# Seating 127 tokens instead of 128 in the expert rounds of a two-block model

## The chip, the cores and the metric

The kernel runs on one core of one Trainium2 chip. The metric is device time in microseconds (us), a median over runs. Lower is better. A core has TensorE (PE; its weight loads are listed apart as PEld), VectorE (DVE), ScalarE (ACT), GpSimd (POOL) and SyncE (SP), each with its own instruction stream; they meet at semaphores. Here SP issues nearly all weight transfers.

## The reference, cut to what matters

One token sequence of 256 tokens, width 1024, goes through a hybrid block (state-space, dilated attention and pooling branches, then a feed-forward layer) and through a second model of two layers. The last layer's feed-forward part is a mixture of eight experts with two chosen per token; the change lies there.

```
def moe_swiglu(h, router_w, router_b, wg, wu, wd):
    logits = (h @ router_w).astype(jnp.float32) + router_b.astype(jnp.float32)
    top_val, top_idx = lax.top_k(logits, TOP_K)           # TOP_K = 2, 8 experts
    top_w = jax.nn.softmax(top_val, axis=-1)
    gates = jnp.sum(jax.nn.one_hot(top_idx, N_EXPERTS) * top_w[..., None], axis=-2)
    out = jnp.zeros_like(h)
    for e in range(N_EXPERTS):
        out = out + gates[..., e:e + 1] * swiglu(h, wg[e], wu[e], wd[e])
    return out
```

`swiglu` multiplies by a gate and an up matrix (1024 x 3584 each), forms silu(gate) * up, and multiplies by a down matrix (3584 x 1024). All inputs are float32.

## The kernel before, in words

Everything ahead of the mixture is a fixed list of weight chunks: SP brings each into a ring of three slots, and a chunk goes out when TensorE has released the slot of the chunk three before (`lin_done`). At a few places other transfers are put into the same queue. One is the filler copy at L527: it copies rows of an expert's weights, as finite numbers, into those blocks of the DRAM tensor `expert_rows` that no round may come to write (1024 rows), just ahead of the weights of stage `gate_b`, which the matmuls at L1300 read.

**Router.** TensorE makes the logits (L1530). VectorE then picks two experts for each token, TensorE ranks each expert's tokens by triangular matmuls (L1537 to L1541), and VectorE turns ranks into numbers in a chain of small instructions, most of them waiting on VectorE's own counter (`settle`). `slot_of` holds, for each token and each round, rank - 1 - 128 * pass; a round's selection matrix is one where that equals a seat number. `rounds` gets the number of rounds (8, or 16 if any expert has more than 128 tokens) and, for each token, the rows of `expert_rows` from which its two results are fetched at the end. The counter `vector2` then lets all engines read the number of rounds and enter the rounds' loop.

**A round** treats one expert and up to 128 seated tokens. Its 44 MB of weights come in 42 halves of 1 MB (28 of gate and up, 14 of down), issued by SP (L547) into seven places; a half's place is free again when VectorE has read it (`low_ready`). float32 products are made as three products of a rounded 4-byte form (float32r, "rounded" below): each operand is split into a high part, the value rounded, and a low part, the rest. ScalarE casts the half to `w_high` (L2324), VectorE subtracts to get `w_low` (L3374), and TensorE multiplies. The stationary operand is a tile of the seated tokens, 128 contracted rows by 128 seats (`tokens_hl`, or `hidden_hl` in the down product), the moving operand 512 columns of the weights: per half four pairs of matmuls on `w_high` (high and low part of the tokens, L1588) and four on `w_low` (L1593), 12 in all, each with a weight load of its own.

The hidden tile silu(gate) * up comes out with seats on the partitions. TensorE transposes it in pieces of 128x128 against an identity matrix (`turn_hidden`, L1559), ScalarE casts four such pieces at once from PSUM to the high part (L2336), VectorE subtracts to the low part (L3388). Seven times a round. Within a round the next tokens are fetched, transposed (L1572) and modulated, and the previous output is written to `expert_rows`.

What sets the order: each engine runs its own instruction list; for a half m, ScalarE waits for the landing and for the release of `w_high`'s buffer by TensorE, VectorE for ScalarE, and TensorE for both, in program order. If the number of rounds is over 8, SP issues all experts' weights a second time.

Of the kernel before, what the change touches and what calls it, by code (L numbers as in the profile page):

```python
# [14 lines left out]
P = 128  # L15
# [7 lines left out]
S = 256  # L23
# [9 lines left out]
LEVELS = (1, 2, 4, 8, 16, 32)  # L33
F_EXPERT = 3584
EXPERTS = 8
ROUNDS = TT * EXPERTS


def alibi_slopes(n):
# [279 lines left out]
def build(nc, w, consts_dram, const_at, out, scratch):  # L319
    with ExitStack() as ctx:  # L320
# [49 lines left out]
        tokens_hl = split_sb("tokens_hl", 2, KT, P)  # L370
        hidden_hl = split_sb("hidden_hl", 2, F_EXPERT // P, P)
        h_split = h_high, h_low
        assert 5 * HALF + 2 * (KT + F_EXPERT // P) * P <= HIGHS * PART + 2 * SLAB + XN
        ps = ctx.enter_context(nc.psum_tensor("ps", [P, 8, 512], F32))
        A = alloc_views(arena_t)
# [116 lines left out]
        def _(sp):  # L492
# [13 lines left out]
            for i, (pieces, kt, n, _) in enumerate(plan.chunks):  # L506
                if i >= RING:
                    sp.wait_ge(lin_done, plan.chunks[i - RING][3])
                else:
                    sp.wait_ge(sem("slab_used"), (4, 8, 10)[i])  # L510
                if i == 2 * RING + 1:
                    sp.dma_start(consts[:, n_early:n_const], consts_dram[:, n_early:n_const]).then_inc(rows_in, 16)
                    for name in SPREAD:
                        sp.dma_start(spr(name), w[name].broadcast_to([P, SPREAD[name][1]])).then_inc(rows_in, 16)
                    sp.dma_start(router[:], w["moe_router_w_2"][0].rearrange("(k p) e -> p k e", p=P)
                                 ).then_inc(rows_in, 16)
                if i == plan.stage["ffn"][0] + RING:
                    for at, name in ((LRU_A, "lru_gate_a_w_2"), (LRU_X, "lru_gate_x_w_2")):
                        sp.dma_start(A(at, KT, P), w[name][0].rearrange("n i j -> i n j")).then_inc(sem("tables_in"), 16)
                for name, stage in (("dist", "v"), ("pool", "pool_mix")):  # L520
                    if i == plan.stage[stage][0]:
                        first, end, at = TABLES[name]
                        a, b = const_at[first][0], const_at[end][0]
                        sp.wait_ge(sem("line_out"), 16)
                        sp.dma_start(A(at, b - a), consts_dram[:, a:b]).then_inc(sem("tables_in"), 16)
                if i == plan.stage["gate_b"][0]:
                    sp.dma_start(expert_rows[(EXPERTS + 1) * P:, :], moe_down[0, 0:EXPERTS * P, :]  # L527
                                 ).then_inc(sem("rows_moved"), 16)
                if i == plan.stage["qkv_b"][0]:
# [17 lines left out]
                sp.dma_start(landing(m).rearrange("p (k n) -> p k n", n=src.shape[2]), src  # L547
                             ).then_inc(half_landed[half_at(m)], 16)

            def expert_weights(before, e, from_half=0):  # L550

                for m in range(from_half, E_STEPS):
                    sp.wait_ge(sem("low_ready"), e * E_STEPS + (before * E_STEPS + m - HALVES + 1))
                    expert_half(e, m)

            for m in range(2 * RING):
# [2 lines left out]
                expert_half(0, m)  # L559
            sp.wait_ge(sem("routed"), 1)  # L560
            expert_half(0, 2 * RING)
            expert_weights(0, 0, HALVES)
            with sp.Fori(1, EXPERTS) as e:
                expert_weights(0, e)
            sp.wait_ge(sem("vector2"), 6)
            more = sp.value_load(rounds[0:1, 1:2], min_val=0, max_val=EXPERTS)
            with sp.If(more > 0):
                with sp.Fori(0, EXPERTS) as e:
                    expert_weights(EXPERTS, e)
            sp.end_ifs()  # L570

            for t in range(TT):
# [98 lines left out]
        def _(pe):  # L671
# [883 lines left out]
            def turn_hidden(i, f):  # L1555

                pe.wait_ge(sem("moe_hidden"), i * GU + (f + 1))
                for j in range(4):
                    mm = pe.transpose(ps[:, 6 + f % 2, j * P:(j + 1) * P], hidden[:, f % 2, j * P:(j + 1) * P], ident)  # L1559
                mm.then_inc(sem("hidden_turned"), 1)  # L1560

            def number_tokens():
# [17 lines left out]
            with pe.Fori(0, n_rounds) as i:  # L1580
                def split_product(m, n, banks, acts, k0, k_tiles, start, stop):
# [3 lines left out]
                    for h, bank in enumerate(banks):  # L1585
                        for k in range(k_tiles):
                            for x_ in range(2):
                                pe.matmul(ps[:, bank, :], acts[:, x_, k0 + k, :], high[:, k, h * 512:(h + 1) * 512],  # L1588
                                          start=(start and k + x_ == 0), stop=False)
                    pe.wait_ge(sem("low_ready"), i * E_STEPS + (m + 1))  # L1590
                    for h, bank in enumerate(banks):
                        for k in range(k_tiles):
                            mm = pe.matmul(ps[:, bank, :], acts[:, 0, k0 + k, :], low[:, k, h * 512:(h + 1) * 512],  # L1593
                                           start=False, stop=(stop and k == k_tiles - 1))
                    return mm

# [32 lines left out]
        def _(act):  # L1629
# [687 lines left out]
            with act.Fori(0, n_rounds) as i:  # L2317
                for m in range(E_STEPS):
# [14 lines left out]
                    if m >= 10 and m % 4 == 2 and m < 10 + 4 * GU:  # L2333
                        c = (m - 10) // 4
                        act.wait_ge(sem("hidden_turned"), i * GU + (c + 1))
                        nc.scalar.copy(hidden_hl[:, 0, 4 * c:4 * c + 4, :].rearrange("p a b -> p (a b)"), ps[:, 6 + c % 2, :]  # L2336
                                       ).then_inc(sem("hidden_copied"), 1)
                    if 33 <= m < 37:
                        modulated(i + 3, m - 33)
# [14 lines left out]
        def _(dve):  # L2354
# [928 lines left out]
            ranks = ps[:, 1, 0:16].rearrange("p (t e) -> p t e", t=2)  # L3283
            tt(lg, ranks, mask, ALU.mult)
            L.settle()
            for r in range(TT):
                ts(slot_of[:, :, r * EXPERTS:(r + 1) * EXPERTS], lg, -1.0 - P * r, ALU.add)
            L.settle()
            select = A(ESEL, TT, P)

# [6 lines left out]

            build_selection(0).then_inc(sem("selected"), 1)
            dve.wait_ge(sem("routed"), 3)
            L(V.tensor_reduce(best[:, 0:1], ps[:, 7, 0:8], AX.X, ALU.max))  # L3300
            L.settle()
            ts(best[:, 1:2], best[:, 0:1], P + 0.5, ALU.is_gt, 1.0 * EXPERTS, ALU.mult)
            L.settle()
            ts(best[:, 0:1], best[:, 1:2], 1.0 * EXPERTS, ALU.add)
            L.settle()
            copy(rounds[:, 0:2], best)
            over = A(MO + 64, TT, EXPERTS)
            ts(over, lg, P + 0.5, ALU.is_gt, 1.0 * (EXPERTS - 1) * P, ALU.mult)
            L.settle()
            tt(over, over, lg, ALU.add)  # L3310
            L.settle()
# [45 lines left out]
            with dve.Fori(0, n_rounds) as i:  # L3357
# [9 lines left out]
                for m in range(E_STEPS):  # L3367
# [16 lines left out]
                    if m >= 10 and m % 4 == 2 and m < 10 + 4 * GU:  # L3384
                        f = (m - 10) // 4
                        dve.wait_ge(sem("hidden_copied"), i * GU + (f + 1))
                        high, low = (hidden_hl[:, j, 4 * f:4 * f + 4, :].rearrange("p a b -> p (a b)") for j in range(2))
                        V.tensor_tensor(low, ps[:, 6 + f % 2, :], high.bitcast(F32), ALU.subtract)  # L3388
                    if 33 <= m < 37:
                        ins = modulate(i + 3, (m - 29,))  # L3390
                        if m == 36:
# [57 lines left out]
```

## Time and profile before

| | |
|---|---|
| median of 3 runs | 2215.63 us (2211.79 to 2216.18) |
| the profiled execution's own time: its span, first to last instruction | 2210.3 us |
| TensorE matmuls, busy | 2130.1 us (96%) |
| TensorE weight loads, busy | 1807.9 us (82%) |
| VectorE, busy | 1730.5 us (78%) |
| ScalarE, busy | 1345.5 us (61%) |
| moved by DMA | 621.27 MB, 281 GB/s on average |
| mean granted TensorE clock | 0.990 |

Busy shares are means over the whole span. Matmuls overlap in the profile: the record of one lasts longer than the step to the next, since it includes the way through the array. So steps are taken from starts. The chain of waits is followed back from the last instruction, and gives each stretch of time to the work that was on it.

### The profile page before, as it was taken

Reading aid. Unit: us, or ns where it says so; the run is one execution under the profiler, and the core shown is the slowest. Engines: PE = TensorE matmul, PEld = TensorE weight load, DVE = VectorE, ACT = ScalarE, POOL = GpSimd, SP = SyncE. Lnnn points to the kernel's source line nnn. Section 1 sums busy time; section 2 is a strip of 40 time slices with the busy share of each in tenths; the row PEclk is TensorE's granted clock in tenths of the full one; section 3 lists DMA queues with packets and bytes.
Section 4 is the critical chain, followed back from the end, with each engine's and each line's share of the span. In section 5 each row is a group of like instructions: output and inputs, shape, how many; then the busy total and the mean of one; then the engine's idle time right before and its main releaser. Section 6 shows DMA issues by size and latency. Waiting matters only on the chain.

```text
span 2210.3 us, 30651 instructions
## 1 busy us (share of the span) xinstructions
PE 2130.1 (96%) x11803; PEld 1807.9 (82%) x11803; DVE 1730.5 (78%) x1691; ACT 1345.5 (61%) x1445; POOL 106.9 (5%) x138
## 2 busy tenths in 40 slices
PE   7999999999999999999999999999999999999995
PEld 6877897789878695998897788888888888888884
DVE  7567667777764764677889888988988888988996
ACT  4754445565434423443684678777777777777874
POOL 2000000000010010101000000000000000000000
PEclk9999999999999999999999999999999999999998
DMA  8854654557876312777765899999999999999994
GB/s 316 290 191 170 222 191 157 181 200 258 299 247 247 134 67 77 272 253 287 246 224 187 296 380 373 393 365 391 363 390 375 383 366 388 378 378 390 368 388 164
DMA packets 249520, 621.27 MB, mean 281 GB/s; under 512 B 13722, under 2 KB 22293, under 8 KB 249366
## 3 DMA queue, kind: packets, MB, share of 16 engines
q1 hardware_dynamic: 229524, 530.29, 65.8%
q0 software_dynamic: 16864, 81.86, 10.4%
q10 hardware_dynamic: 3042, 7.87, 0.9%
q8 instruction: 63, 1.03, 0.2%
q14 instruction: 27, 0.22, 0.0%
HBM read 611.60 MB, written 12.58 MB: 282 GB/s over the span
## 4 chain that ended last, share of the span: by engine, by line
PE 82%; DVE 10%; ACT 3%; DMA 2%; issue 2%; ACTq 0%; POOL 0%; DVEq 0%; POOLq 0%
PE ps L1588 27%; PE ps L1593 14%; PE ps L723 13%; PE ps L769 9%; PE ps L750 6%; DVE ring_low L2359 2%; DVE ada L2368 2%; DVE arena L2368 2%; PE ps L825 2%; ACT arena L1634 1%; DVE arena L2359 1%; PE ps L1559 1%; PE ps L1377 1%; ACT part_high L1637 1%; DMA arena<-in_w_ada 1%
## 5 line engine op out<-in xcount | busy, mean ns | idle before, releaser
L3374 DVE TENSOR_TENSOR w_low<-ring,w_high 128x2048 fp32r<-128x2048 f32 x288 | 655.5, 2288 | 87.3 <-PE ps L1593 66.6
L2324 ACT CAST w_high<-ring 128x2048 fp32r<-128x2048 f32 x288 | 549.1, 1910 | 175.5 <-PE ps L1593 156.5
L1637 ACT CAST part_high<-ring 128x1024 fp32r<-128x1024 f32 x287 | 296.6, 1048 | 282.0 <-PE ps L769 115.0
L1588 PE MATMUL ps<-w_high,tokens_hl 128*128 128x512 f32 x1792 | 449.3, 393 | 2.0 <-ACT w_high L2324 2.0
L2359 DVE TENSOR_TENSOR ring_low<-ring,part_high 128x1024 fp32r<-128x1024 f32 x287 | 341.3, 1218 | 138.3 <-ACT part_high L1637 136.4
L1588 PEld LDWEIGHTS ps<-w_high,tokens_hl 128*128 128x128 f32 x1792 | 334.4, 188 | 70.5 <-ACT w_high L2324 2.2
L769 PE MATMUL ps<-part_high,arena_split 128*128 128x512 f32 x752 | 237.4, 396 | 6.2 <-issue 4.2
L1593 PE MATMUL ps<-w_low,tokens_hl 128*128 128x512 f32 x896 | 240.2, 390 | 0.1
L1588 PE MATMUL ps<-w_high,hidden_hl 128*128 128x512 f32 x896 | 224.0, 392 | 0.0
L1593 PEld LDWEIGHTS ps<-w_low,tokens_hl 128*128 128x128 f32 x896 | 168.3, 188 | 36.3 <-DVE w_low L3374 0.6
L1588 PEld LDWEIGHTS ps<-w_high,hidden_hl 128*128 128x128 f32 x896 | 166.4, 188 | 33.6
L2368 DVE SCALAR_TENSOR_TENSOR ada<-slab,small,ada 128x1536 f32<-128x1536 f32 (+1 forms) x88 | 156.9, 1783 | 35.8 <-DMA slab<-in_ada_w 18.2
L769 PEld LDWEIGHTS ps<-part_high,arena_split 128*128 128x128 f32 x752 | 140.0, 188 | 42.6 <-issue 11.0
L723 PE MATMUL ps<-h_high,part_high 128*128 128x256 f32 x1120 | 160.4, 286 | 6.3 <-ACT h_high L1637 5.1
L723 PE MATMUL ps<-h_high,ring_low 128*128 128x256 f32 x1120 | 158.1, 284 | 2.9 <-DVE ring_low L2359 2.8
L723 PE MATMUL ps<-h_low,part_high 128*128 128x256 f32 x1120 | 156.9, 283 | 0.0
L723 PEld LDWEIGHTS ps<-h_high,part_high 128*128 128x128 f32 x1120 | 144.8, 190 | 10.1 <-issue 10.0
L723 PEld LDWEIGHTS ps<-h_high,ring_low 128*128 128x128 f32 x1120 | 145.0, 191 | 4.2 <-DVE ring_low L2359 3.9
L1637 ACT COPY arena<-ps 128x512 f32<-128x512 f32 (+5 forms) x116 | 57.3, 544 | 149.0 <-PE ps L1332 30.6
L769 PE MATMUL ps<-ring_low,arena_split 128*128 128x512 f32 x376 | 147.9, 393 | 0.0
L723 PEld LDWEIGHTS ps<-h_low,part_high 128*128 128x128 f32 x1120 | 144.5, 190 | 0.0
L1593 PE MATMUL ps<-w_low,hidden_hl 128*128 128x512 f32 x448 | 119.9, 389 | 0.0
(303 smaller groups left out, 2427.4 us busy)
## 6 DMA issues: line engine op xcount, KB each, us to landing
ring<-in_moe_w_gate SPq DMA_DIRECT2D x96, 1024.0 KB, 7.7
ring<-in_moe_w_up SPq DMA_DIRECT2D x96, 1024.0 KB, 7.9
ring<-in_moe_w_down SPq DMA_DIRECT2D x96, 1024.0 KB, 7.0
slab<-in_ada_w POOLq DMA_DIRECT2D x64, 768.0 KB, 5.5
ring<-in_w_in SPq DMA_DIRECT2D x19, 2048.0 KB, 7.8
ring<-in_w_ff SPq DMA_DIRECT2D x16, 2048.0 KB, 8.7
hT<-in_moe_w_up SPq DMA_DIRECT2D x16, 1024.0 KB, 7.7
hT<-in_moe_w_gate SPq DMA_DIRECT2D x16, 1024.0 KB, 8.3
```

The source lines that it names most:

```text
L723: mm = pe.matmul(ps[:, bank + j // 2, (j % 2) * S:(j % 2 + 1) * S], w_[y_][:, k - k0, j * P:(j + 1) * P], h_split[x_][:, at + k, :], start ...
L750: mm = pe.matmul(outs[t], h_split[x_][:, k, t * P:(t + 1) * P], w_[y_][:, k - k0, :], start=(x_ + y_ + k == 0), stop=(last and (y_, k) == ...
L769: mm = pe.matmul(ps[:, 4 + 2 * t + h, :], lhs(x_, k)[:, t * P:(t + 1) * P], w_[y_][:, 0, h * 512:(h + 1) * 512], start=(begin and j == 0), ...
L825: mm = pe.matmul(ps[:, bank, i * S:(i + 1) * S], wt[:, k, (2 * j + i) * P:(2 * j + i + 1) * P], rhs[:, k, :], start=(k == 0), stop=(k == K ...
L1377: mm = pe.matmul(ps[:, TU_BANK[b], sl], U[b][:, sl], TTr[:, b, sl], start=True, stop=True)
L1588: pe.matmul(ps[:, bank, :], acts[:, x_, k0 + k, :], high[:, k, h * 512:(h + 1) * 512], start=(start and k + x_ == 0), stop=False)
L1593: mm = pe.matmul(ps[:, bank, :], acts[:, 0, k0 + k, :], low[:, k, h * 512:(h + 1) * 512], start=False, stop=(stop and k == k_tiles - 1))
L1637: L(nc.scalar.copy(o, i), s)
L2324: nc.scalar.copy(high, whole).then_inc(sem("high_ready"), 1)
L2359: L(V.tensor_tensor(o, a, b, op), s)
L2368: L(V.scalar_tensor_tensor(out=o, in0=a, scalar=c, in1=b, op0=op, op1=op2), s)
L3374: V.tensor_tensor(low, whole, high.bitcast(F32), ALU.subtract).then_inc(sem("low_ready"), 1)
```

## The change

A round seats 127 tokens (`SEATS = P - 1`). All matmuls of the split products use a stationary tile of 127 columns and write 127 PSUM partitions; the hidden tile's transposes take 127 rows and stream 127 columns; the two copies of the turned hidden tile write 127 of each 128 columns. Tiles keep their places and their distance of 128. Since 256 tokens need three passes of 127 in the worst case, `PASSES` is 3: `slot_of` has 24 columns, the arithmetic of `rounds` counts passes by two comparisons in place of one, SP's second loop runs `more` times over the experts, and the filler copy covers 2048 rows instead of 1024.

```
+SEATS = P - 1
+PASSES = -(-S // SEATS)
+ROUNDS = PASSES * EXPERTS
...
+        def seated(a):
+            return a.rearrange("p (k n) -> p k n", n=P)[:, :, 0:SEATS]
...
-                    sp.dma_start(expert_rows[(EXPERTS + 1) * P:, :], moe_down[0, 0:EXPERTS * P, :]
+                    sp.dma_start(expert_rows[(EXPERTS + 1) * P:, :], moe_down[0, 0:(PASSES - 1) * EXPERTS * P, :]
...
+            more = sp.value_load(rounds[0:1, 1:2], min_val=0, max_val=PASSES - 1)
             with sp.If(more > 0):
-                with sp.Fori(0, EXPERTS) as e:
-                    expert_weights(EXPERTS, e)
+                with sp.Fori(0, more) as again:
+                    with sp.Fori(0, EXPERTS) as e:
+                        expert_weights(e, earlier=again)
...
-                    mm = pe.transpose(ps[:, 6 + f % 2, j * P:(j + 1) * P], hidden[:, f % 2, j * P:(j + 1) * P], ident)
+                    mm = pe.transpose(ps[:, 6 + f % 2, j * P:j * P + SEATS], hidden[0:SEATS, f % 2, j * P:(j + 1) * P],
+                                      ident[0:SEATS, 0:SEATS])
...
-                                pe.matmul(ps[:, bank, :], acts[:, x_, k0 + k, :], high[:, k, h * 512:(h + 1) * 512],
+                                pe.matmul(ps[0:SEATS, bank, :], acts[:, x_, k0 + k, 0:SEATS], high[:, k, h * 512:(h + 1) * 512],
...
-                            mm = pe.matmul(ps[:, bank, :], acts[:, 0, k0 + k, :], low[:, k, h * 512:(h + 1) * 512],
+                            mm = pe.matmul(ps[0:SEATS, bank, :], acts[:, 0, k0 + k, 0:SEATS], low[:, k, h * 512:(h + 1) * 512],
...
-                        nc.scalar.copy(hidden_hl[:, 0, 4 * c:4 * c + 4, :].rearrange("p a b -> p (a b)"), ps[:, 6 + c % 2, :]
+                        nc.scalar.copy(hidden_hl[:, 0, 4 * c:4 * c + 4, 0:SEATS], seated(ps[:, 6 + c % 2, :])
...
-            for r in range(TT):
-                ts(slot_of[:, :, r * EXPERTS:(r + 1) * EXPERTS], lg, -1.0 - P * r, ALU.add)
+            for r in range(PASSES):
+                ts(slot_of[:, :, r * EXPERTS:(r + 1) * EXPERTS], lg, -1.0 - SEATS * r, ALU.add)
...
-            ts(best[:, 1:2], best[:, 0:1], P + 0.5, ALU.is_gt, 1.0 * EXPERTS, ALU.mult)
+            ts(best[:, 1:2], best[:, 0:1], SEATS + 0.5, ALU.is_gt)
+            ts(over[:, 0, 0:1], best[:, 0:1], 2 * SEATS + 0.5, ALU.is_gt)
             L.settle()
-            ts(best[:, 0:1], best[:, 1:2], 1.0 * EXPERTS, ALU.add)
+            tt(best[:, 1:2], best[:, 1:2], over[:, 0, 0:1], ALU.add)
+            L.settle()
+            ts(best[:, 0:1], best[:, 1:2], 1.0 * EXPERTS, ALU.mult, 1.0 * EXPERTS, ALU.add)
...
-            ts(over, lg, P + 0.5, ALU.is_gt, 1.0 * (EXPERTS - 1) * P, ALU.mult)
+            ts(over, lg, SEATS + 0.5, ALU.is_gt, 1.0 * EXPERTS * P - SEATS, ALU.mult)
+            ts(beyond, lg, 2 * SEATS + 0.5, ALU.is_gt, 1.0 * EXPERTS * P - SEATS, ALU.mult)
+            L.settle()
+            tt(over, over, beyond, ALU.add)
...
-                        V.tensor_tensor(low, ps[:, 6 + f % 2, :], high.bitcast(F32), ALU.subtract)
+                        V.tensor_tensor(low, seated(ps[:, 6 + f % 2, :]), high.bitcast(F32), ALU.subtract)
```

## Rows read from the trace of the kernel before

**Rows 1.** The page, part 4: chain that ended last, by line.

```profile
PE ps L1588 27%; PE ps L1593 14%; PE ps L723 13%; PE ps L769 9%; PE ps L750 6%; DVE ring_low L2359 2%; DVE ada L2368 2%; DVE arena L2368 2%; PE ps L825 2%; ACT arena L1634 1%; DVE arena L2359 1%; PE ps L1559 1%; PE ps L1377 1%; ACT part_high L1637 1%; DMA arena<-in_w_ada 1%
```

**Rows 2.** Stretches of rounds 1 and 2: busy us (instructions) by engine, PEclk, DMA, GB/s.

```profile
1232.80:1354.00 121.20, 121.06 (x544) 99.81 (x545) 109.57 (x70) 93.21 (x64) 2.44 (x1) 0.99 0.99 361
...
1354.00:1473.00 119.00, 119.00 (x545) 98.63 (x544) 106.80 (x67) 91.55 (x63) 2.30 (x1) 1.00 1.03 379
```

**Rows 3.** Waits, rounds 2 to 8: engine, tile, line <- releaser: us, times, longest.

```profile
ACT w_high L2324 <- PE ps L1593: 156.9, 230, 1.3
...
DVE w_low L3374 <- PE ps L1593: 67.7, 118, 1.1
```

**Rows 4.** Groups by shape, TensorE: xcount | busy us, mean ns | idle before.

```profile
L1588 PE MATMUL ps<-w_high,tokens_hl 128*128 128x512 f32 x1792 | 449.3, 393 | 2.0 <-ACT w_high L2324 2.0
...
L1593 PE MATMUL ps<-w_low,tokens_hl 128*128 128x512 f32 x896 | 240.2, 390 | 0.1
...
L1588 PE MATMUL ps<-w_high,hidden_hl 128*128 128x512 f32 x896 | 224.0, 392 | 0.0
...
L1593 PE MATMUL ps<-w_low,hidden_hl 128*128 128x512 f32 x448 | 119.9, 389 | 0.0
```

**Rows 5.** Order in time, TensorE, round 3: start us, length us, instruction, xcount.

```profile
1501.19 1.98 PE L1588 MATMUL ps<-w_high,tokens_hl 128*128 128x512 f32 x8
...
1503.91 1.98 PE L1588 MATMUL ps<-w_high,tokens_hl 128*128 128x512 f32 x8
```

**Rows 6.** Order in time, weight loads behind a transposition: one, and with its successor.

```profile
1314.38 0.19 PEld L1588 LDWEIGHTS ps<-w_high,hidden_hl 128*128 128x128 f32 x1
...
1314.38 0.30 PEld L1588 LDWEIGHTS ps<-w_high,hidden_hl 128*128 128x128 f32 x2
```

**Rows 7.** Order in time, plain 4-byte matmuls on TensorE, with their successors.

```profile
726.96 7.07 PE L825 MATMUL ps<-hT,ring 128*128 128x256 f32 x32
...
733.87 1.88 PE L1261 MATMUL ps<-arena,consts 128*128 128x512 f32 x4
...
757.49 7.03 PE L1300 MATMUL ps<-ring,hT 128*128 128x512 f32 x16
...
764.36 0.60 PE L1332 MATMUL ps<-consts,inverse_t 128*128 128x128 f32 x4
```

**Rows 8.** Order in time, rounded 128x512 matmuls of L769, 24 steps apart.

```profile
1047.78 0.39 PE L769 MATMUL ps<-ring_low,arena_split 128*128 128x512 f32 x1
...
1053.32 0.39 PE L769 MATMUL ps<-ring_low,arena_split 128*128 128x512 f32 x1
```

**Rows 9.** Order in time: a 16-bit weight load and its matmul.

```profile
741.64 0.10 PEld L1280 LDWEIGHTS ps<-arena 128*128 128x128 bf16 x1 [0.33 <-issue]
...
741.67 0.38 PE L1280 MATMUL ps<-arena 128*128 128x512 bf16 x1
```

**Rows 10.** Groups by shape in round 2: VectorE's copy of the hidden tile.

```profile
L3388 DVE TENSOR_TENSOR hidden_hl<-ps,hidden_hl 128x512 fp32r<-128x512 f32 x7 | 4.8, 684 | 0.0
```

**Rows 11.** Order in time, VectorE: the router's arithmetic.

```profile
1224.56 0.25 DVE L2363 TENSOR_SCALAR slot_of<-small 128x16 f32<-128x16 f32 x2
...
1226.10 0.18 DVE L2359 TENSOR_TENSOR arena<-arena,small 128x16 f32<-128x16 f32 x1
...
1226.31 0.18 DVE L2368 SCALAR_TENSOR_TENSOR arena<-consts,arena 128x16 f32<-128x16 f32 x1
```

**Rows 12.** Order in time, TensorE: start of the first round.

```profile
1232.82 3.68 PE L1588 MATMUL ps<-w_high,tokens_hl 128*128 128x512 f32 x8 [1.96 <-ACT w_high L2324]
...
1236.30 1.13 PE L1593 MATMUL ps<-w_low,tokens_hl 128*128 128x512 f32 x4
```

**Rows 13.** Order in time, SP's queue: the issue behind the filler copy.

```profile
695.19 0.58 SPq L536 DMA_DIRECT2D ring<-in_ab_w_in  x1
```

**Rows 14.** DMA issues 690 to 725: xcount, KB each, us to landing.

```profile
expert_rows<-in_moe_w_down SPq DMA_DIRECT2D x1, 16.1
...
ring<-in_ab_w_in SPq DMA_DIRECT2D x1, 2048.0 KB, 22.2
```

More of the change, by code:

```diff
@@ L35 @@
 EXPERTS = 8
-ROUNDS = TT * EXPERTS
+SEATS = P - 1
+PASSES = -(-S // SEATS)
+ROUNDS = PASSES * EXPERTS
 def alibi_slopes(n):
@@ L548, in expert_half, with expert_weights @@
                              ).then_inc(half_landed[half_at(m)], 16)
-            def expert_weights(before, e, from_half=0):
+            def expert_weights(e, from_half=0, earlier=None):
                 for m in range(from_half, E_STEPS):
-                    sp.wait_ge(sem("low_ready"), e * E_STEPS + (before * E_STEPS + m - HALVES + 1))
+                    released = e * E_STEPS + (m - HALVES + 1)
+                    if earlier is not None:
+                        released = (earlier * EXPERTS + e) * E_STEPS + (EXPERTS * E_STEPS + m - HALVES + 1)
+                    sp.wait_ge(sem("low_ready"), released)
                     expert_half(e, m)
@@ L561, in _ @@
             expert_half(0, 2 * RING)
-            expert_weights(0, 0, HALVES)
+            expert_weights(0, HALVES)
             with sp.Fori(1, EXPERTS) as e:
-                expert_weights(0, e)
+                expert_weights(e)
             sp.wait_ge(sem("vector2"), 6)
-            more = sp.value_load(rounds[0:1, 1:2], min_val=0, max_val=EXPERTS)
+            more = sp.value_load(rounds[0:1, 1:2], min_val=0, max_val=PASSES - 1)
             with sp.If(more > 0):
-                with sp.Fori(0, EXPERTS) as e:
-                    expert_weights(EXPERTS, e)
+                with sp.Fori(0, more) as again:
+                    with sp.Fori(0, EXPERTS) as e:
+                        expert_weights(e, earlier=again)
             sp.end_ifs()
@@ L3299, in _ @@
             dve.wait_ge(sem("routed"), 3)
+            over, beyond = (A(MO + 64 + 16 * i, TT, EXPERTS) for i in range(2))
             L(V.tensor_reduce(best[:, 0:1], ps[:, 7, 0:8], AX.X, ALU.max))
             L.settle()
-            ts(best[:, 1:2], best[:, 0:1], P + 0.5, ALU.is_gt, 1.0 * EXPERTS, ALU.mult)
+            ts(best[:, 1:2], best[:, 0:1], SEATS + 0.5, ALU.is_gt)
+            ts(over[:, 0, 0:1], best[:, 0:1], 2 * SEATS + 0.5, ALU.is_gt)
             L.settle()
-            ts(best[:, 0:1], best[:, 1:2], 1.0 * EXPERTS, ALU.add)
+            tt(best[:, 1:2], best[:, 1:2], over[:, 0, 0:1], ALU.add)
+            L.settle()
+            ts(best[:, 0:1], best[:, 1:2], 1.0 * EXPERTS, ALU.mult, 1.0 * EXPERTS, ALU.add)
             L.settle()
             copy(rounds[:, 0:2], best)
-            over = A(MO + 64, TT, EXPERTS)
-            ts(over, lg, P + 0.5, ALU.is_gt, 1.0 * (EXPERTS - 1) * P, ALU.mult)
+            ts(over, lg, SEATS + 0.5, ALU.is_gt, 1.0 * EXPERTS * P - SEATS, ALU.mult)
+            ts(beyond, lg, 2 * SEATS + 0.5, ALU.is_gt, 1.0 * EXPERTS * P - SEATS, ALU.mult)
+            L.settle()
+            tt(over, over, beyond, ALU.add)
             L.settle()
@@ L3386, in _ @@
                         dve.wait_ge(sem("hidden_copied"), i * GU + (f + 1))
-                        high, low = (hidden_hl[:, j, 4 * f:4 * f + 4, :].rearrange("p a b -> p (a b)") for j in range(2))
-                        V.tensor_tensor(low, ps[:, 6 + f % 2, :], high.bitcast(F32), ALU.subtract)
+                        high, low = (hidden_hl[:, j, 4 * f:4 * f + 4, 0:SEATS] for j in range(2))
+                        V.tensor_tensor(low, seated(ps[:, 6 + f % 2, :]), high.bitcast(F32), ALU.subtract)
                     if 33 <= m < 37:
```

## The prediction

> **What bounds the kernel now.** I read the page's chain of waits first: the two lines that hold the expert matmuls, L1588 and L1593, are 41% of the chain that ends last [rows 1]. Then the stretches of the eight expert rounds: the first takes 121.2 us and each later one 119, some 954 us of the 2210.3 us span, and in a steady round TensorE is busy for 119.00 of 119.00 us while VectorE has 106.8 and ScalarE 91.6 [rows 2]. A busy TensorE alone proves little, but the waits point the same way: over seven rounds ScalarE waited 156.9 us for it and VectorE 67.7 us, about 22 and 10 us a round [rows 3]. So the rounds take what their matmuls take, one after the other, and the number that counts is the step from one matmul's start to the next. The groups by shape give the count: 1792 + 896 + 896 + 448 = 4032 matmuls of 128x512, that is 504 in each of 8 rounds [rows 4]. The order in time gives the step: the eight matmuls on the high half and four on the low half begin at 1501.19, the next twelve at 1503.91, so 2.72 / 12 = 226.7 ns [rows 5]. 504 x 226.7 ns = 114.3 us; the remaining 4.7 us of the round are 36 transposes and the token numbering. Every nanosecond of that step is worth 4.03 us.
>
> **The change, part by part.**
>
> *Does the number of rounds move?* The count above is one pass over eight experts. The reference's router, on the reference's own inputs, gives the experts between 53 and 81 of the 512 routings. 81 is under 127 as under 128, so a second pass stays unused and the third is only code: 0 us.
>
> *127 stationary columns, the 4032 matmuls.* Rows, contraction and the 512 moving columns stay. What changes is the weight load (127 columns for 128) and the partitions written. I need what the load costs now. Behind a transposition two loads of L1588 together last 0.30 us and one lasts 0.19, so the second began 0.11 us after the first: one load takes 110 ns [rows 6]. It runs beside the stream of the matmul before it, as the plain rows below show, and that stream is twice as long. A column less makes it 110 x 127/128, 0.9 ns shorter, under that cover: nothing. If that cover were gone, the step would be about 214 + 110 = 324 ns (rival D).
>
> But the step holds a surplus that no row explains. A plain 4-byte matmul of 256 columns steps at (733.87 - 726.96) / 32 = 215.9 ns, and of 512 at (764.36 - 757.49) / 16 = 429.4 ns, both with a 128-column load at each step [rows 7]: the difference, 213.5 ns, is the stream of 256 columns, and 2.4 ns is all that load and change-over leave. The rounded 4-byte form used in the rounds needs half as long per column; 213.5 + 2.4 would be 215.9, and it takes 226.7. These 10.8 ns could belong to the form, to the pair of a load and a full-speed stream reading the same memory, or to the load being exactly 128 wide. No row of a rounded matmul with fewer columns exists, so the price is bounded by the nearest rows: from below by 215.9 (surplus gone), from above by the rounded 128x512 matmuls of L769, whose 24 steps from 1047.78 to 1053.32 take 5.54 / 24 = 230.8 ns [rows 8]; matmuls with the same shape and only other operands. I take 226.7, no change: that row is the same instruction with 127/128 of its load, and a surplus from the form or from the shared reading would be the same to within 1/128 (0.1 ns, 0.4 us in all). The ends, for the range, are -10.8 x 4032 = -43.5 us and +4.1 x 4032 = +16.5 us.
>
> The Trainium skill, "TensorE: Matmul & The Clock Gate", section "Weight-path perf modes — Fast Weight Load (FWL) and DoubleRow", says that the fast load is switched on where a tile has 128 weights and the type is not FP32; read literally it covers the rounded type, and 127 columns would lose it. The trace does not bear it out for this type: a 16-bit load of 128 columns lets its matmul start 0.03 us later [rows 9], the rounded one takes 0.11 us [rows 6]. By the rule something is lost here, by the rows there is nothing to lose; what it would cost if the load then stuck out is rival D.
>
> *Transposes of the hidden tile, 28 a round.* The loaded tile keeps 128 columns and has 127 rows, and 127 columns stream instead of 128. All that is not a 128x512 matmul is 4.7 us a round, 37.6 us in all: 1/128 of that is -0.3 us, and if an odd width doubled it, +37.6 us. I take 0, the near end: one column of 128.
>
> *The two copies of the turned hidden tile.* They now write four runs of 127 in place of one of 512. VectorE's takes 684 ns, seven times a round [rows 10], 4.8 us of its 106.8. Even 20% more would be 1 us a round against the 10 us that it waits for TensorE: 0. Without that cover it would be 8 us.
>
> *The router's arithmetic, on the path.* Five small VectorE instructions are added before the counter that releases all engines into the rounds: one more pass in the slot numbers, two comparisons and two additions; both additions are followed by a wait on VectorE's own counter. Two independent ones take 0.25 us where a single one takes 0.17 or 0.18, so 0.08 each for three; the step of a dependent one is 1226.31 - 1226.10 = 0.21 us [rows 11]. 3 x 0.08 + 2 x 0.21 = 0.66 us. ScalarE's first cast and the token tile both follow, and TensorE sat idle before 1232.82 for that cast [rows 12], so all of it counts: +0.7 us. Its first eight matmuls then take 1236.30 - 1232.82 = 3.48 us instead of 1.81, at the lower granted clock (the stretch's mean is 0.99) [rows 2, 12]; a later start can move where the clock rises, by at most those 1.7 us either way.
>
> *The filler copy in DRAM* doubles, from 4.2 to 8.4 MB. It is issued on SP's queue just ahead of the weights of the next stage. Now it lands after 16.1 us, and the 2 MB behind it, issued at 695.19, after 22.2, at 717.4 [rows 13, 14]. Twice the copy makes that about 733.5; the matmuls that read these weights begin at 757.49 [rows 7]. The next weights are issued later and read later. 24 us of slack remain: 0; without it up to 16 us.
>
> *SP's loop* issues the same 336 halves on the same counts in the first pass. 0.
>
> *Sum.* Against the profiled execution, whose own time is given by its span of 2210.3 us: 0 + 0 + 0.7 = 2211.0. The timed runs' median, 2215.63 us, is 5.4 us above that span; the same 0.7 us makes 2216.3.
>
> **Rivals.**
>
> A, the forecast: the step stays, +0.7 us, 2216.3. For it: the load is hidden with 100 ns to spare, and it is not of a faster kind that 127 columns could lose.
>
> B, the surplus belongs to the full-width load, and goes: 4032 x -10.8 + 0.7 = -42.8, 2173 us. For it: 2.4 ns with the plain form against 13.2 here, and VectorE's 106.8 us still fit into the 113.6 us that a round would take. Against: 127 loads almost as much as 128. It decides if the step falls below 225.6 ns; part of it gives a time between.
>
> C, the other side: the step depends on where operands lie (L769 is the same shape and 4.1 ns longer), and 127-wide runs move it to that value: 4032 x 4.1 + 0.7 = +17.2, 2233 us; from a step of 227.6 on it is slower than 0.2%. Against: the tiles keep their addresses and their pitch of 128.
>
> D, the load stops hiding: 324 - 226.7 = 97 ns x 4032 = +392, 2608 us. For it: no row shows how a rounded tile of fewer than 128 columns is loaded; against it the plain matmuls, which hide a 128-column load within 215.9 ns.
>
> E, a second pass: 8 x 119 = 952 us more; only if an expert got over 127 tokens. The largest gets 81.
>
> **How the numbers follow.** What this kernel's runs can tell from no change is about 0.2%, 4.4 us. A has 0.48; its own range is 2211 to 2222 (terms from -1 to +2.4 us, and that 0.2%). B with its partial forms has 0.34, C 0.13 with the transposes and copies, D 0.04, E 0.01. Faster 0.34, same 0.48, slower 0.18. The range runs from 2168, past the whole of B, to 2228: it leaves out D, E and most of C, about 0.16.
>
> **What would show it.** The step over twelve matmuls in a steady round: 226.7 (A), 216 (B), 231 (C), 324 (D); rounds of 119.0, 113.6, 121.1, 168 us. The first matmul of the rounds 0.7 us later than 1232.82. The filler copy near 32 us and no wait of TensorE at 757. 4032 matmuls of 128x512, now on 127 columns; more would be E. I am wrong if the step moves at all.

## The result: 17 us slower, and the profile after

The changed kernel takes 2233.03 us (median of 4 runs, 2229.33 to 2235.11), the kernel before 2215.58 beside it (4 runs, 2211.79 to 2216.18): ratio 1.0077, 95% interval 1.0063 to 1.0091. That is 17.45 us more, where 0.7 was forecast. The profiled execution spans 2233.3 us at a mean granted clock of 0.989.

The chain of waits has kept its shape; L1600 and L1605 are the former L1588 and L1593, L780 the former L769 [rows 1]:

```profile
PE ps L1600 27%; PE ps L1605 14%; PE ps L734 13%; PE ps L780 9%; PE ps L761 5%; DVE ring_low L2371 2%; DVE ada L2380 2%; PE ps L836 2%; DVE arena L2380 2%; DVE arena L2371 1%; ACT arena L1646 1%; PE ps L1570 1%; PE ps L1388 1%; ACT part_high L1649 1%; PE ps L1311 1%
```

The second and the third round, cut at their first matmuls, in the stretches' view (columns as in [rows 2]):

```profile
1361.33:1482.57 121.24, 121.24 (x545) 98.28 (x544) 107.04 (x67) 91.53 (x63) 2.54 (x1) 1.00 1.02 374
1482.57:1603.81 121.24, 121.24 (x545) 98.28 (x544) 107.05 (x67) 91.52 (x63) 2.58 (x1) 1.00 1.01 370
```

A round takes 121.24 us where it took 119.0 to 119.06. The granted clock is 1.00 in both, VectorE has 107.0 us of work for 106.8, ScalarE the same 91.5, and TensorE is busy throughout. From the first matmul of the first round to the start of the last one it is 2209.78 - 1238.41 = 971.4 us for 2187.09 - 1232.82 = 954.3: 17.1 us, all that the timed runs show. (The spans differ by 23.0 us, mostly because the rounds also begin 5.6 us later in this one execution. That start moves from run to run without the change: e4 and e3 below, whose code up to the rounds is the old one, began them at 1231.5 and at 1239.7.)

The waits of rounds 2 to 8 grew by as much as the rounds did, by 16 us each [rows 3]: both feeding engines wait longer for the matmuls, so they don't set the pace.

```profile
ACT w_high L2336 <- PE ps L1605: 173.3, 230, 1.3
...
DVE w_low L3392 <- PE ps L1605: 83.3, 137, 1.4
```

The groups by shape give the count (form `128*127`): again 1792 + 896 + 896 + 448 = 4032 [rows 4]. No second pass runs.

```profile
L1600 PE MATMUL ps<-w_high,tokens_hl 128*127 128x512 f32 x1792 | 454.4, 395 | 2.6 <-ACT w_high L2336 2.6
L1605 PE MATMUL ps<-w_low,tokens_hl 128*127 128x512 f32 x896 | 243.9, 394 | 1.2 <-DVE w_low L3392 1.2
L1600 PE MATMUL ps<-w_high,hidden_hl 128*127 128x512 f32 x896 | 228.3, 396 | 0.0
L1605 PE MATMUL ps<-w_low,hidden_hl 128*127 128x512 f32 x448 | 122.3, 394 | 0.0
```

So it is the step. TensorE's order in time in the third round, around one transposition of the hidden tile (L1570):

```profile
1508.65 2.03 PE L1600 MATMUL ps<-w_high,tokens_hl 128*127 128x512 f32 x8
...
1511.45 2.03 PE L1600 MATMUL ps<-w_high,tokens_hl 128*127 128x512 f32 x8
...
1517.06 0.60 PE L1570 MATMUL ps<-consts,arena 127*128 127x127 f32 x4
...
1520.22 1.98 PE L1600 MATMUL ps<-w_high,tokens_hl 128*127 128x512 f32 x8
1522.04 1.07 PE L1605 MATMUL ps<-w_low,tokens_hl 128*127 128x512 f32 x4
1522.94 1.98 PE L1600 MATMUL ps<-w_high,tokens_hl 128*127 128x512 f32 x8
```

Read the starts, not the lengths. Before the transposition twelve matmuls take 2.80 us, a step of 233.3 ns; behind it they take 2.72 us, 226.7 ns as in [rows 5]. Same instructions, same tiles, same clock, and two speeds. The transpositions and the token numbering cut the eight rounds into 65 unbroken blocks of matmuls. In 24 blocks (936 of 3967 steps) the step is 226.7, in the other 41 it is 233.3; each keeps its step from its tenth matmul or earlier to its end (but for the very first block, which is broken by waits and has both). In the kernel before all 65 come to 226.7. Over all steps (those over 245 ns left out: the first behind each break, and a few waits) the mean is 231.66 ns for 227.36: 4.3 x 4032 = 17.3 us, the whole loss.

### The profile page after: what moved, and what is told of

Same layout as the page of the kernel before. It is cut to its first block, busy times and chain, and to the rows that moved or that the text cites. A ratio compares the mean times of both kernels' runs of the same rounds, so it can differ in the third digit from the quotient of the medians.

```text
span 2233.3 us, 30656 instructions
## 1 busy us (share of the span) xinstructions
PE 2153.4 (96%) x11803; PEld 1808.5 (81%) x11803; DVE 1732.5 (78%) x1696; ACT 1345.1 (60%) x1445; POOL 108.4 (5%) x138
## 4 chain that ended last, share of the span: by engine, by line
PE 82%; DVE 11%; ACT 3%; DMA 2%; issue 2%; POOL 0%; DVEq 0%; POOLq 0%; ACTq 0%
PE ps L1600 27%; PE ps L1605 14%; PE ps L734 13%; PE ps L780 9%; PE ps L761 5%; DVE ring_low L2371 2%; DVE ada L2380 2%; PE ps L836 2%; DVE arena L2380 2%; DVE arena L2371 1%; ACT arena L1646 1%; PE ps L1570 1%; PE ps L1388 1%; ACT part_high L1649 1%; PE ps L1311 1%
## 5 line engine op out<-in xcount | busy, mean ns | idle before, releaser
L1600 PE MATMUL ps<-w_high,tokens_hl 128*127 128x512 f32 x1792 | 454.4, 395 | 2.6 <-ACT w_high L2336 2.6
L1600 PEld LDWEIGHTS ps<-w_high,tokens_hl 128*127 128x127 f32 x1792 | 332.0, 187 | 78.9 <-ACT w_high L2336 3.2
L1605 PE MATMUL ps<-w_low,tokens_hl 128*127 128x512 f32 x896 | 243.9, 394 | 1.2 <-DVE w_low L3392 1.2
L780 PE MATMUL ps<-part_high,arena_split 128*128 128x512 f32 x752 | 237.4, 396 | 6.1 <-issue 4.2
L1600 PE MATMUL ps<-w_high,hidden_hl 128*127 128x512 f32 x896 | 228.3, 396 | 0.0
L1605 PEld LDWEIGHTS ps<-w_low,tokens_hl 128*127 128x127 f32 x896 | 167.4, 187 | 41.6 <-DVE w_low L3392 2.1
L1600 PEld LDWEIGHTS ps<-w_high,hidden_hl 128*127 128x127 f32 x896 | 165.8, 187 | 38.5
L780 PEld LDWEIGHTS ps<-part_high,arena_split 128*128 128x128 f32 x752 | 139.9, 188 | 42.3 <-issue 10.7
L780 PE MATMUL ps<-ring_low,arena_split 128*128 128x512 f32 x376 | 147.8, 393 | 0.0
L1605 PE MATMUL ps<-w_low,hidden_hl 128*127 128x512 f32 x448 | 122.3, 394 | 0.0
```

The lines of the kernel that those rows point to most:

```text
L780: mm = pe.matmul(ps[:, 4 + 2 * t + h, :], lhs(x_, k)[:, t * P:(t + 1) * P], w_[y_][:, 0, h * 512:(h + 1) * 512], start=(begin and j == 0), ...
L1600: pe.matmul(ps[0:SEATS, bank, :], acts[:, x_, k0 + k, 0:SEATS], high[:, k, h * 512:(h + 1) * 512], start=(start and k + x_ == 0), stop=False)
L1605: mm = pe.matmul(ps[0:SEATS, bank, :], acts[:, 0, k0 + k, 0:SEATS], low[:, k, h * 512:(h + 1) * 512], start=False, stop=(stop and k == k_t ...
```

## The experiments

All 17 in one table. "Mean" is that mean over all steps of the expert matmuls; "round" is the time from a steady round's first matmul to the next one's. Where the text below gives no interval the time is of one run, and the step and the round are what is compared. The kernels of e3 to e7 leave out the products of all seats from their width on (e6 and e7 lose tokens by it), those of e8 and e9 put the products into wrong rows; they are there for the time alone.

| run | stationary tile | mean step, ns | round, us | time, us |
|---|---|---|---|---|
| before | columns 0-127 | 227.4 | 119.04 | 2215.6 |
| after | 0-126 | 231.7 | 121.24 | 2233.0 |
| e1 | 0-126 | 232.7 | 121.66 | 2238.2 |
| e2 | 0-127 (rest of the change kept) | 227.2 | 118.97 | 2215.9 |
| e3 | 0-95 | 230.0 | 120.32 | 2224.8 |
| e4 | 0-125 | 233.3 | 121.95 | 2234.0 |
| e5 | 0-119 | 233.3 | 121.93 | 2240.7 |
| e6 | 0-63 | 230.0 | 120.29 | 2226.7 |
| e7 | 0-31 | 231.6 | 121.05 | 2231.4 |
| e8 | 1-127 | 227.3 | 118.95 | 2216.8 |
| e9 | 32-127 | 231.2 | 120.86 | 2229.5 |
| e10 | 0-127, tiles 504 B later | 233.3 | 121.95 | 2243.6 |
| e11 | 0-127, tiles 4 B later | 232.4 | 121.52 | 2234.6 |
| e12 | 1-127 (whole change) | 227.2 | 118.97 | 2214.7 |
| e13 | 0-127, tiles and weights 512 B later (504 were meant) | 227.4 | 119.04 | 2215.3 |
| e14 | 0-127, tiles 64 B later | 233.3 | 121.98 | 2239.1 |
| e15 | 0-127, tiles 128 B later | 232.7 | 121.67 | 2239.8 |
| e16 | 0-127, tiles 256 B later | 227.4 | 119.04 | 2215.1 |
| e17 | 0-127 (arena ahead of the rounds 160 B longer) | 227.4 | 119.05 | 2214.4 |

### Is it the columns at all? (e1, e2, e3)

e1 makes that edit alone, in the kernel before:

```diff
-  pe.matmul(ps[:, bank, :], acts[:, x_, k0 + k, :], high[...
+  pe.matmul(ps[0:127, bank, :], acts[:, x_, k0 + k, 0:127], high[...
```

(and the same in the matmul on `low`).

> The kernel before with one edit: the matmuls of the split products use columns 0 to 126 of their stationary tiles and write 127 PSUM partitions; the seating, the transposes, the copies, the router's arithmetic and the filler copy stay as before (the 128th seat is never computed; no expert has more than 81 tokens). Theory 1 (the narrower load alone changes the step): rounds of about 121.2 us, mean step near 231.7 ns, 2231 to 2233 us, steps of 226.7 and 233.3 in whole blocks between transpositions. Theory 2 (the transposes of 127 rows and columns set a bad start for the matmuls behind them): rounds stay at 119.0 us, 2215 to 2216 us.

e2 is the opposite: the changed kernel with `0:SEATS` taken back in the matmuls, the transposes and the copies of the turned tile; the router, three passes and the doubled filler copy stay.

> The changed kernel with the 128-wide matmuls, transposes and copies put back; 127 seats in the routing, the longer router arithmetic, three passes and the doubled filler copy stay. Theory 1 and theory 2 both: rounds 119.0 us, the first matmul of the rounds 0.7 us later than before or so, in all 2216 us (0 to +2.5 us against before). A rival, that the filler copy or the router arithmetic carries the loss, expects 2225 us or more with rounds of 119.0 us.

e3 is e1 with 96 for 127.

> As e1, but with columns 0 to 95 (seats 96 to 127 are never computed; the largest expert has 81 tokens). If any load shorter than the full width brings the second step of 233.3 ns: rounds near 121 us, 2230 us. If only an odd width does: rounds 119.0 us, step 226.7 ns, 2215 us. If the surplus over the stream is paid per loaded column (13.3 ns for 128): step 213.3 + 10.0 = 223.3 ns, rounds 117.4 us, 2203 us.

e1 takes 2238.16 us, ratio 1.010 (1.008 to 1.012); e2 takes 2215.92, ratio 0.9996 (0.9986 to 1.0005); e3 takes 2224.77, ratio 1.0041 (1.0029 to 1.0054). A steady round of e1, then one of e2:

```profile
1358.22:1479.88 121.66, 121.66 (x546) 98.26 (x544) 107.05 (x67) 91.55 (x63) 2.30 (x1) 1.00 1.01 370
```

```profile
1477.71:1596.67 118.96, 118.96 (x545) 98.61 (x544) 106.78 (x67) 91.55 (x63) 2.33 (x1) 1.00 1.02 381
```

So the narrowed matmuls are the whole loss, and everything else costs nothing that can be measured. e1 loses more than the full change because more of it sits at 233.3: 57 of its 65 blocks, for 41 of 65. Which step a block settles on is decided in its first matmuls. What decides it is not shown: in e1 the eight fast blocks are the first behind the token numbering in each round, and in the changed kernel those blocks are all slow. e1 differs from it in the rounds by 128-wide transpositions and copies, and its tiles lie 64 B earlier in memory (more on that below); no run takes the two apart. e3, with fewer columns, is slow too but less, at a step that none of its three cases had: the price does not grow with the columns that are missing.

### Number, odd width, or place? (e4 to e9)

e4 to e7 are e1 with 126, 120, 64 and 32 columns; e8 and e9 leave columns out at the front (`1:128`, `32:128`).

> As e1, with columns 0 to 125. Odd width theory: step 226.7 ns throughout, rounds 119.0 us. Any-narrower-load theory: a mixture of 226.7 and 233.3 ns as with 127, rounds 119 to 122.4 us (all blocks at 233.3 would be 504 x 6.67 ns = 3.4 us more).

> As e1, with columns 0 to 119. After e3 (96 columns: steps of 228 to 232 in a fixed cycle, mean 230.0) and e4 (126: 233.3 throughout), theory 1 reads: load and stream settle into a fixed cycle whose length depends on the width, and only the full width settles at 226.7; 120 columns, a multiple of 8, then gives 228 to 235 ns in a fixed cycle, rounds of 119.7 to 122.5 us. If a width that fills whole groups of 8 columns is enough: 226.7 ns and 119.0 us, and 96 is the exception.

> As e1, with columns 0 to 63; tokens in seats 64 and up get no product, since three experts have more. If collisions of the load's reads with the stream's make the surplus, half as many reads leave at most about 220 to 225 ns (rounds of 115.7 to 118.3 us). If the surplus is a matter of when load and stream meet, not of how much is loaded: 226 to 234 ns, rounds of 118.8 to 122.5 us.

> As e6, with columns 0 to 31 (tokens in seats 32 and up get no product). A load of a quarter: by the collision count 216 to 220 ns (rounds of 113.7 to 115.7 us); if the meeting alone sets it, still 226 to 234 ns. If even this is slower than 226.7 the width of the load has nothing to do with its length.

> As e1 with 127 columns, but columns 1 to 127 instead of 0 to 126: the same number, with the misaligned end of the run in front (products come out one row lower, so seat 0 gets none and the rest are shifted). Theory 1 (the number of columns decides): steps of 233.3 with some blocks at 226.7, rounds near 121.7 us. Rival (the last column's place decides, since 126 and 127 both stop short of the last 32 bytes): 226.7 ns throughout, rounds of 119.0 us.

> 96 columns as in e3, but columns 32 to 127 instead of 0 to 95 (products come out 32 rows lower, so the tokens are not treated as the reference does). If the place of the run's last column sets the cycle (as e8 against e1 suggests): 226.7 ns, rounds 119.0 us, 2215 us. If number and place act together: another fixed cycle than e3's 228 to 232 ns, between 224 and 234 ns, rounds 117.7 to 122.4 us.

An odd width is not it: 126 is worse than 127 (233.3 in every block) and columns 1-127 are as fast as 128. Nor does a shorter load free time. In the run with 32 columns TensorE's weight loads (59.52 in the line below) fall from 98.6 us a round to 59.5, and the round is 2 us longer than with 128:

```profile
1480.17:1601.23 121.06, 121.06 (x546) 59.52 (x545) 107.09 (x67) 91.44 (x63) 2.51 (x1) 1.00 1.02 372
```

Against it the run with columns 1-127, in TensorE's order in time, third round:

```profile
1480.74 1.98 PE L1588 MATMUL ps<-w_high,tokens_hl 128*127 128x512 f32 x8
...
1483.46 1.98 PE L1588 MATMUL ps<-w_high,tokens_hl 128*127 128x512 f32 x8
```

2.72 us for twelve matmuls of the same form `128*127` that take 2.80 in most blocks with columns 0-126. The number of columns is equal, and so are the PSUM partitions written (`0:127` in e1 and in e8); only which 127 of the 128 words are read differs. e9 qualifies it: 96 columns that end at 127 reach 226.7 in 7 of 65 blocks only. So with 127 columns the place of the load's end decides; in shorter ones the length has a part.

### Place in memory, or unused columns of the array? (e10, e11, e12)

The narrowed loads also leave columns of the array idle. e10 and e11 use all 128 columns and only move the tiles, by a SHIFT of 126 columns and of one:

```diff
-  tokens_hl = split_sb("tokens_hl", 2, KT, P)
-  hidden_hl = split_sb("hidden_hl", 2, F_EXPERT // P, P)
+  def shifted_sb(name, k):
+      return split_sb(name, (2 * k + 1) * P)[:, SHIFT:SHIFT + 2 * k * P].rearrange("p (a k n) -> p a k n", a=2, n=P)
+  tokens_hl = shifted_sb("tokens_hl", KT)
+  hidden_hl = shifted_sb("hidden_hl", F_EXPERT // P)
```

> The kernel before, full 128 columns, but all stationary tiles of the rounds begin 126 columns (504 bytes) later in memory, so that a tile's last column lies where column 125 of another tile lay (as in e4, modulo the 512 bytes of a tile). If the address modulo 512 bytes of the last column sets the cycle: 233.3 ns as in e4, rounds 122 us, 2233 us. If the number of unloaded columns at the tile's end does (the array's last columns left out): 226.7 ns, rounds 119.0 us, 2215 us.

> As e10, with a move of one column (4 bytes): the last column lies at the start of a 512-byte piece, a place that no run has had. By the address theory a new cycle, anything from 220 to 236 ns (rounds of 115.7 to 123.4 us); by the theory of the array's last columns 226.7 ns and 119.0 us.

e12 is the changed kernel with its 127 seats in columns 1 to 127 in place of 0 to 126:

```diff
-  return a.rearrange("p (k n) -> p k n", n=P)[:, :, 0:SEATS]
+  return a.rearrange("p (k n) -> p k n", n=P)[:, :, 1:P]
-  ts(slot_of[...], lg, -1.0 - SEATS * r, ALU.add)
+  ts(slot_of[...], lg, -1.0 * SEATS * r, ALU.add)
```

(with `1:P` in both matmuls, the transposes and the copies, and no token assigned to column 0).

> The changed kernel with its 127 seats in columns 1 to 127 of every tile instead of 0 to 126 (seat numbers, transposes and copies moved by one column; column 0 is left out of the products). By every theory that fits e1 to e8: steps of 226.7 ns, rounds of 119.0 us, 2216 us, so the change's 17 us come back with all 127 seats, three passes and the longer router in place. If the change's transposes of 127 rows or its copies cost something of their own, 2218 us or more.

e10, full width:

```profile
1490.05 2.03 PE L1593 MATMUL ps<-w_high,tokens_hl 128*128 128x512 f32 x8
...
1492.85 2.03 PE L1593 MATMUL ps<-w_high,tokens_hl 128*128 128x512 f32 x8
```

2.80 us for twelve, with no column idle: idle columns of the array are not needed for the loss. The tile's last column ends 8 B short of the end of a 512 B piece, as in the run with columns 0-125, and both have 233.3 ns and rounds of 121.95 us. One column's shift, e11, is enough to lose 2.5 us a round. And e12 has the whole change without the loss: 2214.74 us, ratio 0.9995 (0.9983 to 1.0007).

### Own place or distance, and within how many bytes? (e13 to e16)

Places and distances are counted here modulo 512 B, the length of one stationary tile: in the kernel before all tiles of the rounds lie whole multiples of it apart. e13 was to move the weight tiles along with the stationary ones, by one line ahead of both:

```diff
-  w_high, w_low = split_sb("w_high", 3, HALF), split_sb("w_low", 2, HALF)
+  _, w_high, w_low = split_sb("pad", 126), split_sb("w_high", 3, HALF), split_sb("w_low", 2, HALF)
```

e14, e15 and e16 are e10 with a SHIFT of 16, 32 and 64.

> Before, full 128 columns, with an unused run of 126 columns ahead of w_high: weights and stationary tiles all lie 504 B later, so their distance is as before and the stationary tiles' own place is as in the run that moved them alone (233.3 ns, rounds of 121.95 us). Theory own place: the step goes by where the stationary tile itself ends, so 233.3 ns again, rounds of 121.9 us, about 2235 us. Rival distance: it goes by how the loaded and the streamed tile lie to each other, so 226.7 ns, rounds of 119.05 us, about 2216 us.

> Before, full 128 columns, stationary tiles alone 16 columns (64 B) later. If only the place within 64 B counts: 226.7 ns, rounds of 119.05 us, about 2216 us. If the place within 512 B counts: another step, 229 to 234 ns, rounds of 120.2 to 122 us, 2225 to 2240 us. A step under 226 ns would be a place better than the one before, each ns worth 4 us.

> Before, full 128 columns, stationary tiles alone 32 columns (128 B) later. If only the place within 64 or 128 B counts: 226.7 ns, rounds of 119.05 us. If the place within 512 B counts: 229 to 234 ns, rounds of 120.2 to 122 us. Its last column lies where column 31 of the next 512 B lies, as in the run with columns 0 to 31 alone (231.6 ns): if the last column's place decides by itself, about 231.6.

> Before, full 128 columns, stationary tiles alone 64 columns (256 B) later. If only the place within 64, 128 or 256 B counts: 226.7 ns, rounds of 119.05 us. If the place within 512 B counts: 229 to 234 ns. Its last column lies as in the run with columns 0 to 63 alone (230.0 ns): if the last column's place decides by itself, about 230.0, rounds of 120.3 us.

One steady round each of e13, e14 and e16 (one of e2 is shown above):

```profile
1476.20:1595.24 119.04, 119.04 (x545) 98.63 (x544) 106.80 (x67) 91.56 (x63) 2.33 (x1) 1.00 1.02 374
```

```profile
1360.39:1482.37 121.98, 121.98 (x546) 98.75 (x544) 107.08 (x67) 91.60 (x63) 2.52 (x1) 1.00 1.01 369
```

```profile
1475.53:1594.56 119.03, 119.03 (x545) 98.64 (x544) 106.80 (x67) 91.56 (x63) 2.32 (x1) 1.00 1.02 377
```

e13 does not settle the first question, though it was made for it. The pad of 504 B is rounded up when the tensors are placed: in the built program `w_high` begins at byte 50944 of a partition where it began at 50432. All tiles lie 512 B later, so that both theories expect 226.7. e2 settles it against e14. The changed kernel's `slot_of` is 64 B longer, and with it all tiles of the rounds, loaded and streamed, lie 64 B later than before, in e2 as well. So `tokens_hl` begins at the same byte, 91456, in e2 and in e14, and `hidden_hl` at the same place within 512 B. In e2, where the streamed tiles came along, a round takes 118.96 us; in e14, where they stayed, 121.98. What counts is how the loaded tile lies to the streamed one. 256 B more between them changes nothing; 64 and 128 B cost about as much as 504. The guess that the last column's place decides by itself falls here: columns 0-31 and the full tile moved by 128 B end alike and give 231.6 and 232.7; columns 0-63 and the tile moved by 256 B end alike and give 230.0 and 227.4 (226.7 in the blocks).

### Does it hold for the line that rival C took its price from? (e17)

In the kernel before, `ring_low` begins 19480 columns behind `arena_split`, 96 B past a multiple of 256 B; L769 streams it in one matmul of three against a tile of `arena_split`. e17 makes that distance a multiple of 256 B.

```diff
-ARENA = 19480
+ARENA = 19520
```

> Before, with the arena 40 columns longer (19520 for 19480), so that the tiles behind it (ring, ring_low, h_high) begin a multiple of 256 B behind arena_split and part_high and not 96 B past one. The expert rounds are as before (226.7 ns, 119.05 us). Theory distance, if it holds for other lines too: in L769, where one of three matmuls streams ring_low against a tile of arena_split 96 B off, the step falls from its mean of 231.4 ns to 226.7: 1128 matmuls x 4.7 ns = 5.3 us, and L750 may give about 1 us more (some 470 steps, of which half stream against a tile 96 B off); L723 pairs the same tiles the other way round with 256 columns at 120.6 ns, and no row says what it would do. So 2205 to 2212 us against about 2215.5. Rival: the 226.7 ns are a matter of the rounds alone, or L769 is held by other things (its order of two tiles, its waits): 231 ns again and no difference within 0.2%.

L769 in the stretch of [rows 8], again 24 steps apart:

```profile
1047.51 0.39 PE L769 MATMUL ps<-ring_low,arena_split 128*128 128x512 f32 x1
...
1052.95 0.39 PE L769 MATMUL ps<-ring_low,arena_split 128*128 128x512 f32 x1
```

5.44 / 24 = 226.7 ns where it was 230.8. So that line's surplus over 226.7 goes with the distance too; in e2, where `ring_low` and `arena_split` both lie 64 B later, the line's mean stays at 231.4. Over the whole line e17's mean falls from 231.4 to 228.7 only, not to the 226.7 expected (many short blocks don't settle), L750's from 223.6 to 221.3. The time expected, 2205 to 2212 us, was missed: 2214.44 us, ratio 0.9994 (0.9983 to 1.0004). By these means, as an estimate, L769 and L750 give about 1100 x 2.6 + 600 x 2.3 = 4.2 us, and L723, which streams 256 columns, takes 121.6 for 120.6 ns with both tiles aligned: 3340 x 1.0 = 3.3 us back. So a multiple of 256 B is the best distance seen for 512 columns and not the best for 256. No run beats the kernel before by more than the noise.

## Why the prediction was wrong

**The step that failed** is "*127 stationary columns*: I take 226.7, no change", with its reason: that row "is the same instruction with 127/128 of its load, and a surplus from the form or from the shared reading would be the same to within 1/128". It priced the load by its amount. The runs show that a smaller amount saves nothing (59.5 or 98.6 us of loading a round, 121.06 or 119.04 us of round) and that the place matters: leaving out the last word costs 4.3 ns a step in the changed kernel and 5.3 in e1, leaving out the first costs nothing (e8, e12). That the narrowed load is slow for the same reason as the moved tile, its place against the stream, is argued: no run moved the streamed tile against a narrowed load.

**Rival C was the true case.** Its mechanism, "the step depends on where operands lie", and its direction came in. That its price (4.1 ns from L769, 4.3 measured) and its time of 2233 us did so as well is luck: 4.3 is the mean over 24 blocks that lose nothing and 41 that lose 6.6 ns, and e1 with the same columns lost 5.3 ns and 22 us. Its chance of 0.13 was too low, and the sentence against it, "the tiles keep their addresses and their pitch of 128", was wrong twice. All tiles moved by 64 B together (the section on the change has them in their old places), which costs nothing (e2, e12); and 0:127 moves the end of each load but not its beginning, and a load has two ends. The prediction also had the clue and used it only as a far bound: two rows of one instruction form with unlike steps, 226.7 and 230.8, say that the form alone does not set the step, and with equal forms little is left but operands and order.

**What was expected to show it** (four steps for four cases) would have been read rightly from the mean (231.7 for C's 231); that there would be two steps side by side, 226.7 and 233.3, was not foreseen.

**Rival B** is out: no run settled below 226.7 in the rounds, down to 32 columns, so the 10.8 ns over the plain form's 215.9 do not belong to the load's width. Where they come from stays open.

**Rival D and the fast load.** The step never lost its cover: a load of 127 columns behind a transposition takes what one of 128 took [rows 6],

```profile
1528.72 0.30 PEld L1600 LDWEIGHTS ps<-w_high,tokens_hl 128*127 128x127 f32 x2
```

against 0.19 us for the first alone, so again 110 ns. The rule of the Trainium skill, "TensorE: Matmul & The Clock Gate", section "Weight-path perf modes — Fast Weight Load (FWL) and DoubleRow", by which fewer than 128 weights lose the fast load, does nothing here: 127 columns, if they are the right ones, step as 128 (226.7 ns in e8). Whether the rounded form had the fast load before, no run shows. The prediction compared unlike times there, from the 16-bit load to its own matmul (0.03 us) and from one rounded load to the next (0.11 us); the load behind the 16-bit one also began 0.03 us after it, at 741.67, so the reading stands.

**The other terms held.** The transposes, before and after, by shape:

```profile
L1559 PE MATMUL ps<-consts,arena 128*128 128x128 f32 x224 | 33.5, 271 | 0.0
L1570 PE MATMUL ps<-consts,arena 127*128 127x127 f32 x224 | 33.5, 271 | 0.0
```

The odd width neither doubles them nor helps. The hidden copies: e12 keeps them and loses nothing. The router: from the first slot numbers to the release of the rounds VectorE takes 1233.65 - 1229.55 = 4.10 us,

```profile
1229.55 0.33 DVE L2375 TENSOR_SCALAR slot_of<-small 128x16 f32<-128x16 f32 x3
...
1233.65 0.06 DVE L3341 MEMSET small<- 128x1 f32 x1
```

where it took 1228.06 - 1224.56 = 3.50: 0.60 for the 0.66 worked out. The filler copy landed after 28.2 us (about 32 expected) and the weights issued behind it at 697.72 landed 36.2 later:

```profile
ring<-in_ab_w_in SPq DMA_DIRECT2D x1, 2048.0 KB, 36.2
expert_rows<-in_moe_w_down SPq DMA_DIRECT2D x1, 28.2
```

That is 733.9 us (733.5 forecast), and the matmuls that read them began at 760.42, 2.9 us later than before, of which 2.5 were there when the weights were issued: hidden. e2 carries both and is within 0.2% of before.

## What to carry to other kernels

When a tile that TensorE loads is narrowed, check the step before and after. Dropping one column at the front and keeping the end where it was cost nothing here (e12); dropping 32 there did cost, 3.9 ns a step (e9). Of the six distances tried between the loaded and the streamed tile, 0 and 256 B gave the best step for rounded matmuls of 512 columns. Look up where the built program puts the tiles: a pad of 504 B became 512 in e13, and eight more columns of a small tile for each half of the tokens moved every tile of the rounds by 64 B. Two steps of one instruction form in one trace are a warning that the operands' places matter: take the row with the unlike step as a likely price, not as a far bound. And before pricing an edit by how much less it does, ask what else it moves.

## What the runs showed of the hardware that was not expected

- Back-to-back rounded 128x512 matmuls have settled states. Behind a transposition up to some ten steps of 224 to 240 ns pass, then the step is 226.7 or 233.3, or a repeated cycle (231 and 236 ns by turns in most blocks of e14; 231, 232, 228, 229 in e3), to the end of the block. With columns 0-126 two states exist side by side; a block's first steps tell which it is, and what picks it is open.
- For full tiles the state goes by the distance in memory of the loaded and the streamed tile (e2 against e14): 0 and 256 B give 226.7, offsets of 4, 64, 128 and 504 B give 232.4 to 233.3 on the mean, at a granted clock of 1.00 in the rounds throughout. That load and stream read the same memory and get in each other's way would explain it; it is argued here, not shown, and why a load's length has a part (230.0 to 233.3 ns between 32 and 120 columns, in no order) is open.
- Matmuls of 256 columns answer otherwise: with the tiles brought to a multiple of 256 B nearly all of L723's steps became 120 ns, from a spread of 113 to 125 whose mean was a nanosecond less.
